# A decoder layer on one core: no clearing of semaphores between stages, scale and shift moved to the gathered rows, the first gather in the routing block, row transposes ahead of the others

## The chip, the core and the metric

The kernel runs on one core of a Trainium2 chip. Its time is in device microseconds (us), from the start to the end of one execution; lower is better. The engines are TensorE (PE), VectorE (DVE), ScalarE (ACT), GpSimd (POOL) and SyncE (SP, which only issues transfers). 16 DMA engines move the data.

## The reference, cut to what matters

One layer over 512 tokens of width 2048, all in float32: a mixer, a layer norm, a mixture of experts with an embedding beside it, and a second layer norm.

```python
mix = hybrid_mixer(h, w_in, ..., w_out)          # SSD heads and top-k attention, one output projection
h   = layer_norm(ALPHA * h + mix, ln1_g, ln1_b)  # (x - mean) * rstd * g + b
ffn = grouped_moe(h, router_w, router_b, w_gate, w_up, w_down)
#   router: sigmoid(h @ router_w); best group of 4 experts, top 2 in it; 32 experts in all
#   expert e, on the rows sent to it: (silu(x @ w_gate[e]) * (x @ w_up[e])) @ w_down[e]
#   every token: sum of its two experts' rows, weighted
ple = sigmoid(h @ ple_gate_w) * (p @ ple_w)
out = layer_norm(ALPHA * h + ffn + ple, ln2_g, ln2_b)
```

## The kernel before

The work stands in five blocks, one after the other. A block gives each engine its own program; engines meet inside it by semaphores, and at its end all of them meet. Nothing but the written order sets what an engine does next.

**Projection** (`run_projection`, to 693 us). `x @ w_in` in panels of 512 columns, every operand split into a high and a low part, with attention and convolution between the panels. At its end GpSimd stores the last panels of z (`store`, L751) and waits for these stores; ScalarE waits for the store of the convolved part (L547).

**Mixer and routing** (`run_mix`, 702 to 964 us). The SSD scan and the output projection, 16 chunks of `w_out` in two halves. Then the first layer norm and the routing, tile by tile (a tile t is 128 tokens, there are 4):

- ScalarE writes `h[:, t] = (h - mean) * rstd` (L1233, semaphore `normed`).
- TensorE transposes that (`turn_tile`, L1065); ScalarE and VectorE write it to `hT` with gain and bias of the norm (`out_of_psum`), which lie along the partitions there. The router's product reads `hT` (`logit_parts`).
- TensorE transposes `hT` back (`turn_back`, L1074), four units of four transposes a tile, through four PSUM banks. ScalarE copies each unit into `h` (L1246, `back_out`), and unit u+4 waits for the copy of unit u. SyncE stores each tile of `h`, now with gain and bias, to `scr.h1` (L983).
- VectorE picks groups and experts. TensorE counts rows by expert (L1126) behind `turn_back` of tiles 0 to 2 in its order, then come ranks and block starts, `turn_back(3)`, and the table of tokens by expert (L1144). VectorE turns that into `slot_token` (L1445, `tokens_ready`) and `slot_pair`, then works out the gates and `over_info`, to L1459. GpSimd writes index patterns (L1472 to L1483) that VectorE waits for in the middle of the projection.

SyncE's order at the end of this block is: first down weights, first gate and up weights (L971, 8 MB, once the last product is done), the stores of `h`.

**Experts** (`run_moe`, 964 to 2015 us). 32 experts in a loop, each on up to 64 rows. The weights of one expert are 12 MB and have one buffer: two gate and up chunks `gu`, two down chunks `dn`. SyncE loads a chunk for the next expert when TensorE has used it (L1597, L1607), and after every fourth expert a slice of the embedding's weights, 2.25 MB in pieces of 1 KB (L1611, L1612). In one turn e of the loop

- TensorE: hidden product (L1539, 64 records), `turn_hidden` (L1547, after ScalarE's copy `both_sb`, L1729), one tile of the embedding product (L1653, L1657), `turn_x` for expert e+1 (L1530, 8 transposes, after the gather has landed), down product (L1554, 32 records).
- ScalarE: `both_sb`, two sigmoids, the transposed rows out of PSUM (`x_from_psum`, L1569, two copies), the down product out of PSUM (L1742).
- VectorE: `token_copy` for block e+1, the products that make `hid_sb`, the embedding's part, `pair_copy` for e once half of the down product is out.
- GpSimd: gather of the rows of block e+1 (L1806) once `token_copy` is done, scatter of expert e's result to `scr.yt` (L1812) once its down product is out. So the gather for e+1 stands behind the scatter of e-1.

The first gather is issued in this block, after `token_copy(0)` and after VectorE has cleared `xg` (L1769); a row that an expert doesn't fill is not fetched. At the end ScalarE waits for the last scatters (L1748).

**Result** (`run_result`, to the end). The second layer norm: gain and bias are spread over the partitions by TensorE (L1878), the two expert rows of every token are loaded, added and normalised.

`clear_semaphores` (L1952) runs after the projection and after the experts: GpSimd clears all semaphores in one range, then all engines meet once more.

## Time and profile before

| | us |
|---|---|
| median of 3 runs | 2068.19 (2068.08 to 2069.63) |
| the profiled execution's own time | 2066.77 |
| its span in the trace | 2065.3 |

| engine | busy us | share of the span |
|---|---|---|
| TensorE matmul | 1907.4 | 92% |
| TensorE weight load | 1221.3 | 59% |
| VectorE | 581.4 | 28% |
| ScalarE | 470.8 | 23% |
| GpSimd | 109.0 | 5% |

The page also cuts the span into 40 slices of 51.6 us: busy tenths of each engine, the granted clock of TensorE in tenths (PEclk), the busy share of the DMA engines and the GB/s that they moved. In the first 20 slices the DMA engines are at two to eight tenths, in the next 18 at nine or more and at 416 to 428 GB/s. In the timelines a row is one instruction or some alike ones merged (xN): start, duration, engine, line of the kernel, what it writes and reads, and in brackets how long the engine was idle before it and who ended that. "DMA to landing" is the time from a transfer's issue to its completion.

### The profile page before, as it was taken

To read this page: it belongs to the slowest core of one execution; us is meant where nothing else is said; L and a number is where in the kernel's file an instruction comes from. 1 tells how busy PE (TensorE), PEld (TensorE's weight loads), DVE (VectorE), ACT (ScalarE), POOL (GpSimd) and SP (SyncE) were. 2 spreads that over 40 slices of the span, in tenths; PEclk is the share of its full clock that TensorE was granted. 3 is DMA by queue.
4 is the path that set the end of the run, shared out by engine and by line. 5 is a ranking of instruction groups with operands and counts; after the bars stand their busy time and mean duration, and the time that the engine had idled before them with its cause. 6 is when DMAs were issued, how large, how long until landed. Compare 5 with 4: busy or idle time off the path is not lost. (4 is left out here: it accounts for less than half of the span.)

```text
span 2065.3 us, 23448 instructions
## 1 busy us (share of the span) xinstructions
PE 1907.4 (92%) x9103; PEld 1221.3 (59%) x9103; DVE 581.4 (28%) x1073; ACT 470.8 (23%) x770; POOL 109.0 (5%) x149
## 2 busy tenths in 40 slices
PE   7999999999999799996999998999989999999982
PEld 6777777877788677774545444454444544444440
DVE  3223335864565274754000000000000000000007
ACT  3223332223333454233111010110101101011013
POOL 0000000000000000000000000000000000000000
PEclk9999999999999999997999999999999999999995
DMA  6333333432333442536899999999999999999955
GB/s 240 102 113 112 112 112 105 149 106 88 132 132 122 176 141 72 179 116 265 366 418 417 428 417 428 427 419 427 418 427 428 417 427 418 426 428 416 427 213 244
DMA packets 113327, 568.55 MB, mean 275 GB/s; under 512 B 17876, under 2 KB 36992, under 8 KB 85632
## 3 DMA queue, kind: packets, MB, share of 16 engines
q1 hardware_dynamic: 95602, 524.91, 63.3%
q0 software_dynamic: 14864, 35.68, 4.7%
q10 hardware_dynamic: 2816, 7.37, 1.0%
q8 instruction: 28, 0.46, 0.1%
q14 instruction: 17, 0.14, 0.0%
HBM read 546.38 MB, written 38.83 MB: 283 GB/s over the span
## 5 line engine op out<-in xcount | busy, mean ns | idle before, releaser
L1539 PE MATMUL mbank<-gu,xT 128*64 128x512 f32 x2048 | 455.7, 602 | 32.3 <-DMA gu<-in_w_up 31.6
L1539 PEld LDWEIGHTS mbank<-gu,xT 128*64 128x64 f32 x2048 | 150.7, 139 | 332.6 <-issue 306.5
L312 PE MATMUL bank<-xhi,whi 128*128 128x512 f32 x704 | 283.6, 403 | 6.4 <-issue 5.3
L312 PE MATMUL bank<-xlo,whi 128*128 128x512 f32 x704 | 276.1, 392 | 0.0
L312 PE MATMUL bank<-xhi,wlo 128*128 128x512 f32 x704 | 275.7, 392 | 0.0
L1554 PE MATMUL mbank<-dn,hid_sb 128*64 128x512 f32 x1024 | 226.8, 595 | 0.0
L1653 PE MATMUL mbank<-gain,hT 128*128 128x256 f32 x1024 | 226.3, 379 | 0.0
L1653 PEld LDWEIGHTS mbank<-gain,hT 128*128 128x128 f32 x1024 | 192.4, 190 | 24.8
L567 DVE TENSOR_TENSOR wlo<-raw,whi 128x2048 fp32r<-128x2048 f32 x53 | 121.4, 2292 | 178.2 <-ACT whi L424 178.0
L1777 DVE TENSOR_TENSOR act_sig<-mbank,act_sig 128x256 f32<-128x256 f32 x32 | 13.6, 425 | 556.8 <-ACT act_sig L1731 556.8
L312 PEld LDWEIGHTS bank<-xhi,whi 128*128 128x128 f32 x704 | 133.1, 189 | 46.0 <-issue 19.8
L312 PEld LDWEIGHTS bank<-xlo,whi 128*128 128x128 f32 x704 | 133.0, 189 | 29.0
L1554 PEld LDWEIGHTS mbank<-dn,hid_sb 128*64 128x64 f32 x1024 | 70.7, 137 | 131.8 <-issue 127.9
L312 PEld LDWEIGHTS bank<-xhi,wlo 128*128 128x128 f32 x704 | 133.2, 189 | 25.6
L424 ACT ACTIVATE whi<-raw 128x2048 fp32r<-128x2048 f32 x53 | 101.6, 1916 | 166.8 <-PE bank L312 113.6
L1729 ACT ACTIVATE both_sb<-mbank 128x512 f32<-128x512 f32 x32 | 19.1, 597 | 464.7 <-PE mbank L1539 464.7
L1812 POOL DMA_INDIRECT scratch_yt<-y_out,pair x32 | 32.2, 1007 | 958.3 <-ACT y_out L1742 958.3
L1742 ACT ACTIVATE y_out<-mbank 128x512 f32<-128x512 f32 x64 | 38.2, 597 | 185.2 <-PE mbank L1554 185.2
L1782 DVE TENSOR_TENSOR sig_emb<-mbank,sig_emb 128x256 f32<-128x256 f32 x32 | 13.6, 425 | 209.4 <-PE mbank L1657 209.4
L1001 PE MATMUL obank<-whi,att_hi 128*128 128x512 f32 x128 | 55.2, 432 | 9.6 <-DVEq L1321 9.6
L1733 ACT ACTIVATE sig_emb<-mbank 128x256 f32<-128x256 f32 x32 | 12.3, 385 | 208.8 <-PE mbank L1653 208.8
L630 DVE SCALAR_TENSOR_TENSOR score<-relu,iws_pass,score 128x128 f32<-128x128 f32 (+3 forms) x64 | 35.3, 552 | 81.2 <-ACT relu L490 77.9
(316 smaller groups left out, 1938.1 us busy)
## 6 DMA issues: line engine op xcount, KB each, us to landing
dn<-in_w_down SPq DMA_DIRECT2D x64, 2048.0 KB, 15.5
gu<-in_w_gate SPq DMA_DIRECT2D x64, 2048.0 KB, 17.8
gu<-in_w_up SPq DMA_DIRECT2D x64, 2048.0 KB, 22.3
raw<-in_w_in SPq DMA_DIRECT2D x52, 1024.0 KB, 5.0
raw<-in_w_out SPq DMA_DIRECT2D x16, 1024.0 KB, 5.2
gain<-in_ple_gate_w SPq DMA_DIRECT2D x8, 2048.0 KB, 16.6
fy<-scratch_yt SPq DMA_DIRECT2D x8, 1024.0 KB, 11.6
scratch_qkT<-stage POOLq DMA_DIRECT2D x16, 256.0 KB, 3.9
```

The costliest lines, as they stand in the source:

```text
L312: last = pe.matmul(acc[t][:], b[:, kk, cut], a[:, kt, :], start=first, stop=final)
L424: act.activation(whi[c % SPLIT_SLOTS][:], raw[:, c], ACT.Copy).then_inc(hi_ready, 1)
L567: dve.tensor_tensor(wlo[s][:], raw[:, c], whi[s][:].bitcast(FP32), ALU.subtract).then_inc(split_ready, 1)
L630: dve.scalar_tensor_tensor(out=score[q][:], in0=relu[:, n % 2, 0:width(q)], scalar=iws_pass[:, q, hh:hh + 1], in1=score[q][:], op0=ALU.mul ...
L1001: last = pe.matmul(acc[t][:], a, b[:, kk, :], start=(not final and kk == 0 and j == 0), stop=(final and kk == KC - 1 and j == 2))
L1539: last = pe.matmul(hid[side * CAP:(side + 1) * CAP, :], xT[:, kt, :], gu[j][:, side, kk, :], start=(kt == 0), stop=(kt == DK - 1))
L1554: last = pe.matmul(down[b][half * CAP:(half + 1) * CAP, :], hid_sb[:, c * FC + f, :], dn[c][:, f, half * HW + b * PW:half * HW + (b + 1) * ...
L1653: last = pe.matmul(gate_bank[:, 0:UW], keep.hT[:, kt, t * P:(t + 1) * P], pg[:, kt, :], start=(kt == 0), stop=(kt == DK - 1))
L1729: act.activation(both_sb[:], hid[:], ACT.Copy).then_inc(hid_out, 1)
L1742: act.activation(y_columns(i % 2, b), down[b][:], ACT.Copy).then_inc(y_out_ready, 1)
L1777: dve.tensor_tensor(act_sig[:], gate_turned, act_sig[:], ALU.mult).then_inc(half_ready, 1)
L1812: pool.indirect_dma_start(out=half_pairs, out_offset=bass.IndirectOffsetOnAxis(ap=pair[i][:, 0:1], axis=0), in_=y_out[i][:], in_offset=Non ...
```

## The change

Eight edits, most of them in the two middle blocks:

1. `clear_semaphores` is gone. After the projection the spent semaphores are cleared one by one by GpSimd at the start of the next block. The waits for stores at the ends of the projection and of the experts go too; whoever reads the data waits instead.
2. `h` is stored as normalised rows, without gain and bias, as soon as `normed` says so (still behind the gate and up loads in SyncE's order). ScalarE's copy of the turned back rows into tile t waits for that store, since it writes the same place.
3. Gathered rows get gain and bias when they leave PSUM after the transposes: half 0 by VectorE in two operations, half 1 by ScalarE in eight. `x_out` becomes one semaphore for each half.
4. The first gather is issued by GpSimd at the end of the routing block, after `tokens_ready` and the four stores. `xg` is cleared there by GpSimd.
5. The first slice of the embedding's weights is loaded at the end of the routing block.
6. In the expert loop `turn_x` stands directly behind the hidden product, ahead of `turn_hidden`, and ScalarE's part of it ahead of the first sigmoid.
7. `p_in` is loaded later and lies elsewhere; two loads bring gain and bias by partition (`x_gain`).
8. Semaphores of one kind are merged (`passed`, `marked`, `mpassed`) and `parts` and `below` share another buffer.

```diff
             def _(sp):
+                sp.wait_ge(keep.xbc_stored, keep.xbc_stores)
                 sp.dma_start(xbc[:, XT:CT, :], src[:, 0:bc, :]).then_inc(xbc_here[0], 16)
...
+                for t in range(TT):
+                    sp.wait_ge(keep.z_stored[t], keep.z_stores)
                 sp.dma_start(z[:], scr.zT.rearrange("(i p) n -> p i n", p=P)).then_inc(z_here, 16)
...
                 for t in range(TT):
-                    sp.wait_ge(back_out, (t + 1) * (DK // 4))
-                    sp.dma_start(scr.h1[t * P:(t + 1) * P, :], h[:, t, :]).then_inc(h_stored, 16)
-                sp.wait_ge(h_stored, 16 * TT)
+                    sp.wait_ge(normed, t + 1)
+                    sp.dma_start(scr.h1[t * P:(t + 1) * P, :], h[:, t, :]).then_inc(h_stored[t], 16)
+                sp.dma_start(pg, ple_gate_w[0].rearrange("(k p) n -> p k n", p=P)[:, :, 0:UW]).then_inc(keep.emb_here, 16)
+                sp.dma_start(keep.pw[:], ple_w[0].rearrange("(k p) n -> p k n", p=P)[:, :, 0:UW]).then_inc(keep.emb_here, 16)
...
                     act.wait_ge(turned_back, u + 1)
+                    if u % (DK // 4) == 0:
+                        act.wait_ge(h_stored[t], 16)
                     act.activation(h[:, t, cols], turn[u % 4][:], ACT.Copy).then_inc(back_out, 1)
...
             def _(pool):
+                for s in keep.spent:
+                    pool.sem_clear(s)
...
                 pool.wait_ge(y_lo, XT)
+                pool.memset(keep.xg[:], 0.0).then_inc(filled, 1)
...
+                pool.wait_ge(filled, 11)
+                for t in range(TT):
+                    pool.wait_ge(h_stored[t], 16)
+                pool.wait_ge(tokens_ready, 1)
+                pool.indirect_dma_start(out=keep.xg[:], out_offset=None, in_=scr.h1.rearrange("t (h c) -> (t h) c", h=2),
+                                        in_offset=bass.IndirectOffsetOnAxis(ap=keep.slot_token[:, 0:1], axis=0),
+                                        bounds_check=2 * SEQ - 1, oob_is_err=False).then_inc(keep.x_here, 16)
...
+        def x_by_vector(dve, done, count):
+            own, source, gains = x_parts(0)
+            every = (P, 2, KG // 2, CAP)
+            dve.tensor_tensor(own, source, gains[0].unsqueeze(3).broadcast_to(every), ALU.mult).then_inc(x_scaled, 1)
+            dve.wait_ge(x_scaled, count)
+            dve.tensor_tensor(own, own, gains[1].unsqueeze(3).broadcast_to(every), ALU.add).then_inc(done, 1)
+
+        def x_by_scalar(act, done):
+            own, source, gains = x_parts(1)
+            for h in range(2):
+                for kk in range(KG // 2):
+                    last = act.activation(own[:, h, kk], source[:, h, kk], ACT.Identity, bias=gains[1][:, h, kk:kk + 1],
+                                          scale=gains[0][:, h, kk:kk + 1])
+            last.then_inc(done, 1)
...
                             hidden(pe, j).then_inc(gu_used, 1)
+                        pe.wait_ge(x_here, 16 * (e + 2))
+                        turn_x(pe, x_turned, free=e + 1)
                         pe.wait_ge(hid_out, 1 + e + 1)
                         pe.wait_ge(act_ready, e + 1)
                         turn_hidden(pe).then_inc(hid_turned, 1)
                         embedding(n, i)
 
-                        pe.wait_ge(x_here, 16 * (e + 2))
-                        turn_x(pe, x_turned, free=2 * e + 1)
                         pe.wait_ge(act_ready, 1 + e + 1)
...
                         act.activation(both_sb[:], hid[:], ACT.Copy).then_inc(hid_out, 1)
+                        act.wait_ge(x_turned, 2 * (e + 1) + 2)
+                        x_by_scalar(act, x_out[1])
                         act.wait_ge(hid_turned, e + 1)
...
                         dve.wait_ge(x_turned, 2 * (e + 1))
                         token_copy(dve, e + 1, token_ready)
+                        dve.wait_ge(x_turned, 2 * (e + 1) + 1)
+                        x_by_vector(dve, x_out[0], e + 2)
                         dve.wait_ge(sig_ready, e + 1)
...
-            clear_semaphores()
+            still_used = [*keep.z_stored, keep.xbc_stored, *keep.pool_loads]
+            keep.spent = [s for s in taken if all(s is not u for u in still_used)]
```

## Rows read from the trace of the kernel before

**Rows 1.** Stretches: us, busy PE, PEld, DVE, ACT, POOL; then PEclk, DMA share, GB/s.

```profile
1022.70:1053.60 30.90, 30.16 (x146) 15.08 (x144) 2.01 (x6) 3.64 (x7) 2.01 (x2) 1.00 1.01 421
1270.00:1278.00 8.00, 5.36 (x18) 1.75 (x20) 0.00 (x0) 0.00 (x0) 0.00 (x0) 0.79 1.02 429
```

**Rows 2.** TensorE's waits, 986 to 2016 us: total us, times, longest.

```profile
PE mbank L1539 <- DMA gu<-in_w_up: 31.6, 13, 3.8
PE mbank L1547 <- ACT both_sb L1729: 22.3, 32, 0.7
```

**Rows 3.** SyncE's DMA issues in order: start us, us, line, what.

```profile
702.24 0.37 SPq L945 DMA_DIRECT2D xbc<-scratch_xbcT  x1
...
964.03 0.38 SPq L1611 DMA_DIRECT2D gain<-in_ple_gate_w  x1
...
985.18 0.36 SPq L1597 DMA_DIRECT2D gu<-in_w_gate  x1
...
1016.04 0.33 SPq L1597 DMA_DIRECT2D gu<-in_w_gate  x1
...
2016.44 0.29 SPq L1862 DMA_DIRECT2D gain<-in_ln_g  x1
```

**Rows 4.** TensorE in order: start us, us, line, idle before and releaser.

```profile
973.17 1.94 PE L1530 MATMUL mbank<-ident,xg 128*128 128x128 f32 x8 [14.12 <-DMA xg<-scratch_h,token]
975.80 14.77 PE L1539 MATMUL mbank<-gu,xT 128*64 128x512 f32 x58 [0.69 <-ACT xT L1569]
...
1008.80 13.90 PE L1539 MATMUL mbank<-gu,xT 128*64 128x512 f32 x64
...
1272.64 3.62 PE L1539 MATMUL mbank<-gu,xT 128*64 128x512 f32 x10 [3.61 <-DMA gu<-in_w_up]
```

**Rows 5.** GpSimd in order, same columns.

```profile
693.90 0.54 POOL L755 DMA_DIRECT2D scratch_zT<-stage  x1 [2.18 <-DMA scratch_zT<-stage]
715.67 1.05 POOL L1469 TENSOR_TENSOR xdec<-xdt,to_end 128x512 f32<-128x512 f32 x1 [21.23 <-DVE xdt L1261]
...
966.43 1.12 POOL L1806 DMA_INDIRECT xg<-scratch_h,token  x1 [126.75 <-DVE xg L1769]
...
1011.84 1.02 POOL L1806 DMA_INDIRECT xg<-scratch_h,token  x1 [0.30 <-issue]
...
2008.07 1.00 POOL L1812 DMA_INDIRECT scratch_yt<-y_out,pair  x1 [28.52 <-ACT y_out L1742]
```

**Rows 6.** Landing of gathers: all 33, those issued at 1011.84 and at 1230.14.

```profile
DMA to landing us min/median/max: 3.1/14.5/15.2
...
DMA to landing us min/median/max: 15.2/15.2/15.2
...
DMA to landing us min/median/max: 7.0/7.0/7.0
```

**Rows 7.** ScalarE in order, same columns.

```profile
919.28 2.91 ACT L1226 ACTIVATE hT<-obank,turned_gain 128x128 f32<-128x128 f32 x8 [3.93 <-PE obank L1065]
...
940.88 5.98 ACT L1246 ACTIVATE h<-obank 128x512 f32<-128x512 f32 x12
...
1989.47 0.60 ACT L1729 ACTIVATE both_sb<-mbank 128x512 f32<-128x512 f32 x1 [13.14 <-PE mbank L1539]
```

**Rows 8.** Landing of the h stores issued at 942.97; at 944.93 and 946.89.

```profile
DMA to landing us min/median/max: 6.7/6.7/6.7
...
DMA to landing us min/median/max: 7.2/7.4/7.6
```

**Rows 9.** TensorE in the routing block, same columns.

```profile
939.89 5.72 PE L1074 MATMUL obank<-ident,hT 128*128 128x128 f32 x48
947.95 0.41 PE L1126 MATMUL obank<-ones,sel 128*32 128x1 f32 x8 [2.34 <-DVE sel L1412]
```

**Rows 10.** VectorE in the routing block, same columns.

```profile
959.70 0.21 DVE L1445 TENSOR_TENSOR slot_token<-pair_row,late 128x47 int32<-128x47 f32 x1
...
963.39 0.14 DVE L1459 CAST over_info<-ends 1x1 int32<-1x1 f32 x1
```

More of the change, by code:

```diff
@@ L212, in conv_count @@
             return 2 * CONV_TAPS * (t // 2 + 1) - 1 + t % 2
+        keep.z_stored, keep.z_stores = stored, 16 * (LAST + 1 - CONV_PANELS)
+        keep.xbc_stored, keep.xbc_stores = conv_stored, 16 * (1 + CONV_PANELS)
+        keep.pool_loads = [iq_here, heads_here]
         with nc.Block() as block:
@@ L795, in _ @@
                     store(ZX[0] + CONV_PANELS + n, lambda t: scr.zT[n * PW + t * P:n * PW + (t + 1) * P, :])
-                for t in range(TT):
-                    pool.wait_ge(stored[t], 16 * (LAST + 1 - CONV_PANELS))
 CAP = 64
@@ L874, in run_mix @@
             sem("mv_ready"), sem("var_ready"), sem("root_ready"), sem("rstd_ready"), sem("shift_ready")
-        normed, h_stored = sem("onormed"), sem("h_stored")
+        normed, h_stored = sem("onormed"), [sem(f"h_stored{t}") for t in range(TT)]
         rw = sb("router_sb", [P, DK, N_EXP])
@@ L1525, in turn_x @@
                 if free is not None:
-                    pe.wait_ge(x_out, free + half)
-                pe.sem_inc(mpassed_pe, 1)
+                    pe.wait_ge(x_out[half], free)
+                pe.sem_inc(mpassed, 1)
                 for kk in range(KG // 2):
@@ L1565, in pair_copy, with x_parts @@
                             else keep.slot_pair[:, block:block + 1]).then_inc(done, 1)
-        def x_from_psum(act, half, done):
+        def x_parts(half):
             own = xT[:].rearrange("p (h j k) n -> p j h k n", h=2, j=2)[:, half]
-            act.activation(own, turn[half][:, :].rearrange("p (k h n) -> p h k n", h=2, n=CAP), ACT.Copy).then_inc(done, 1)
+            gains = [keep.x_gain[:, n].rearrange("p h (j k) -> p j h k", j=2)[:, half] for n in range(2)]
+            return own, turn[half][:, :].rearrange("p (k h n) -> p h k n", h=2, n=CAP), gains
+        def x_by_vector(dve, done, count):
[11 more added lines that the diff above has]
+            last.then_inc(done, 1)
         def y_columns(i, b):
@@ L1612, in embedding @@
                     sp.dma_start(pw[:], ple_w[0].rearrange("(k p) n -> p k n", p=P)[:, :, cols]).then_inc(emb_here, 16)
-                embedding(0)
                 with sp.Fori(0, TURNS - 1) as n:
@@ L1666, in _ @@
                             if j == 0:
-                                pe.wait_ge(x_out, 2 * (e + 1))
+                                for half in range(2):
+                                    pe.wait_ge(x_out[half], e + 1)
                                 pe.wait_ge(hid_out, e + 1)
                             hidden(pe, j).then_inc(gu_used, 1)
+                        pe.wait_ge(x_here, 16 * (e + 2))
+                        turn_x(pe, x_turned, free=e + 1)
                         pe.wait_ge(hid_out, 1 + e + 1)
@@ L1693, in _ @@
                 pe.wait_ge(y_out_ready, DN_BANKS * (N_EXP + 1))
-                pe.wait_ge(x_out, 2 * (N_EXP + 1))
+                for half in range(2):
+                    pe.wait_ge(x_out[half], N_EXP + 1)
                 pe.sem_inc(ov_down, 1)
@@ L1701, in _ @@
                         pe.wait_ge(ov_here, 16 * OV_DMAS * (b + 1))
-                        pe.wait_ge(ov_x_out, 2 * (b + 1))
+                        for half in range(2):
+                            pe.wait_ge(ov_x_out[half], b + 1)
                         for j in range(GU_CHUNKS):
@@ L1720, in _ @@
                 act.sem_inc(ov_y_out, DN_BANKS)
-                for half in range(2):
-                    act.wait_ge(x_turned, half + 1)
-                    x_from_psum(act, half, x_out)
+                act.wait_ge(x_turned, 2)
+                x_by_scalar(act, x_out[1])
                 def turn_of(n):
@@ L1733, in turn_of @@
                         act.activation(sig_emb[:], gate_bank[:, 0:UW], ACT.Sigmoid).then_inc(emb_sig, 1)
-                        for half in range(2):
-                            act.wait_ge(x_turned, 2 * (e + 1) + half + 1)
-                            x_from_psum(act, half, x_out)
                         if i >= 2 or not isinstance(n, int):
@@ L1746, in _ @@
                     turn_of(n)
-                for i in range(2):
-                    act.wait_ge(y_stored[i], STORED * (N_EXP // 2))
                 over = blocks_beyond(act)
                 with act.If(over > 0):
+                    for i in range(2):
+                        act.wait_ge(y_stored[i], STORED * (N_EXP // 2))
                     with act.Fori(0, over) as b:
-                        for half in range(2):
-                            act.wait_ge(ov_turned, 2 * b + half + 1)
-                            x_from_psum(act, half, ov_x_out)
+                        act.wait_ge(ov_turned, 2 * b + 2)
+                        x_by_scalar(act, ov_x_out[1])
                         act.wait_ge(ov_hidden, b + 1)
@@ L1767, in _ @@
                 dve.sem_inc(emb_done, 1)
-                token_copy(dve, 0, token_ready)
-                dve.memset(xg[:], 0.0).then_inc(xg_cleared, 1)
+                dve.wait_ge(x_turned, 1)
+                x_by_vector(dve, x_out[0], 1)
                 with dve.Fori(0, TURNS) as n:
@@ L1863, in _ @@
                 sp.dma_start(rows[0:1, 1, :], ln_b).then_inc(rows_here, 16)
+                for stored, count in keep.y_stored:
+                    sp.wait_ge(stored, count)
                 for t in range(TT):
@@ L1980, in decoder_layer @@
             with ExitStack() as own:
+                keep.p_in = allocate(own, "p_in", [P, TT, PLE])
+            with ExitStack() as own:
                 keep.wsm_raw = allocate(own, "wsm_raw", [P, DK, SMALL])
@@ L2001, in decoder_layer @@
                     keep.z = allocate(own, "z", [P, XT, SEQ])
-                with ExitStack() as own:
-                    keep.p_in, keep.parts = allocate(own, "p_in", [P, TT, PLE]), allocate(own, "parts", [P, SEQ])
                 keep.gain = allocate(above, "gain", [P, 2, D])
```

102 lines of the change are left out of this document (53 added, 49 removed).

## The prediction

> **What bounds the kernel now.** I began with the page's slices. TensorE is at nine tenths in nearly all of them; the DMA engines are at nine tenths or more only in the second half, where the experts' weights stream in. The stretches by window say how tight the two are there: in the 30.9 us of one expert TensorE is busy 30.16 us and the DMA share is 1.01 [rows 1]. The waits of TensorE in that loop come next: 31.6 us in all for weights, in 13 places, and 0.7 us in each of 32 experts for ScalarE's copy of the hidden product [rows 2]. An expert with no wait for weights takes 30.85 us (1016.04 less 985.18 in SyncE's issues) [rows 3], but from 991.9 (975.80 plus 16.06) to 1989.5, the ends of the first and the last hidden product [rows 4, 7], the loop needs 997.6 us for 31 experts, 32.2 each. So the weights set the pace on average, and TensorE has little to give: 31.6/31 = 1.0 us an expert, plus the 0.7 us.
>
> Then I followed one expert in time. Its hidden product is 64 records, 13.90 us from 1008.80, and ends at 1022.70 [rows 4]. GpSimd issues the gather of the next expert's rows at 1011.84, behind the scatter of the expert before [rows 5], and it lands 15.2 us later, at 1027.0 [rows 6]. Today nobody minds: the transposes of those rows stand behind the embedding product, just ahead of the down product.
>
> **Row transposes first.** The change puts `turn_x`, and its wait for the gather, directly behind the hidden product. Nothing moves the gather forward: `token_copy` still stands behind `pair_copy` on VectorE, and the gather behind the scatter on GpSimd. So TensorE would stand from 1022.7 to 1027.0, 4.3 us. The 33 gathers have a median of 14.5 us; of the 31 issued in the loop 6 took 6.2 to 7.0 us, as the one at 1230.14 with 7.0, beside the 1 KB packets of an embedding load [rows 6]; the others took 13.2 to 15.2. From gather issue to end of hidden product there are 10.9 us (1022.7 less 1011.84), so the wait is 3.4 to 4.3 us. I take 4.2, near the first experts' value, since a later TensorE thins the weight queue to what it is there. I count it for 30 experts: the embedding load would be issued against an almost empty queue and end before the gather starts, and only the last expert, with no gate and up loads behind its gather, goes free. At the least it is 24 experts at 3.4 us.
>
> Behind that wait in TensorE's order stand `turn_hidden`, the embedding, and the down product, whose end lets SyncE load the next down weights. The order gives something back: the 0.7 us for ScalarE's copy is hidden behind the transposes [rows 2].
>
> An idle TensorE also loses clock. Four stretches of 8 us in the loop have a granted clock of 0.79, 0.21 x 8 = 1.7 us lost in each (the first is shown [rows 1], behind a wait for weights of 3.61 us [rows 4]); the others follow waits of 2.15 to 3.48 us, and no other stretch lost any. About half of the longer waits cost clock. A wait of 4.2 us is longer than any of them (longest 3.8 [rows 2]), so I take 1.2 us for each, between 0 and 1.7.
>
> Sum over the loop: 30 x (4.2 - 0.7 + 1.2) = 141 us, less the last expert's 0.7, less the 31.6 us of waits for weights that disappear because TensorE is now later than the weights, less 4 x 1.7 = 6.8 us of clock lost after them: **+102 us**. An expert then takes 30.85 + 4.7 = 35.55 us; with the weights' pace of 32.2 the DMA engines would stand some 3 us in each, so they hide none of it.
>
> The gather is where a page can be weighed. Alone, before the weights start again, the second gather landed in 3.1 us; beside the weights, in 15.2 [rows 6]. The Trainium skill (DMA: Bandwidth & Descriptors, Anatomy of one DMA) fits a GpSimd-issued DMA as 2.0 us plus its bytes over 436 GB/s, which for the 0.5 MB of 128 rows of 4 KB is an estimate of 3.2 us. By it the gather would be there over 7 us ahead of the transposes and the loop would gain instead of losing; the trace agrees only for the gather that ran alone. The same page (Queues, rings and completion order) says that each DMA engine takes turns between the queues that have work, a packet at a time, which fits the slow one.
>
> **Scale and shift on gathered rows.** ScalarE gets 8 small operations in place of one and VectorE two of 128x512. Eight of 128x128 with scale and bias took 2.91 us [rows 7]; I take 2.5 for eight half as wide (bounds 1.6 and 2.9). In the loop they lie beside the embedding product and cost nothing, as ScalarE is busy for 3.64 of 30.9 us [rows 1]; before the first expert they are on the path.
>
> **Storing normalised rows, and the first gather.** Now ScalarE overwrites tile t of `h` with the turned back rows only when tile t has been stored. The stores stay behind the 8 MB of gate and up loads in SyncE's order, so issuing them earlier moves no landing: the first store landed 6.7 us after 942.97, at 949.7, and the second 7.4 us after 944.9, at 952.3 [rows 8]. ScalarE made its 12 copies from 940.88 in 5.98 us, 0.5 each [rows 7]; now the eighth ends at 952.3 + 2.1 = 954.4. TensorE's 48 transposes (939.89, 5.72 us) use the banks these copies empty, and the counting product at 947.95 stands behind them [rows 9]. It starts at 955 to 957.3, depending on the clock (the transposes that are left take twice the time at the lower level): 7 to 9.3 us late, I take 8.5. All of VectorE's routing hangs on it. The tokens, ready at 959.91 [rows 10], come at 968.4. If the stores cost nothing this term is 0.
>
> The gather then goes out about 0.95 us later (between 0 and 2.4; today it is issued 2.4 us after its block starts, at 966.43, with two small VectorE operations in between [rows 3, 5]), at 969.35: the first gather itself is 3 us later than today. There is a second catch. Where a block ends with a GpSimd DMA, the next begins late: 693.90 to 702.24 and 2008.07 to 2016.44, 8.34 and 8.37 us after the last such DMA was issued [rows 3, 5]. The routing block, whose GpSimd issues nothing today, is followed 0.5 us after VectorE's last result (963.53 to 964.03) [rows 3, 10]. I take that ending as GpSimd's own, and give the clearing and its second barrier 1.2 of the 8.35 us. So the expert block starts 7.15 us after the gather, at 976.5, in place of 964.03. Transposes 1.94 us [rows 4], ScalarE 2.5, and 0.2 between: hidden product at 981.2 against 975.80 [rows 4], **+5.4 us**. Bounds: with no delay by stores and none by the block's end, 964.1 + 4.6 = 968.7, -7.1; with 9.3 and 2.9, +6.6.
>
> **No clearing between stages.** Two borders have it. By the above each keeps its 7.15 us behind the last GpSimd DMA and loses 1.2; the removed waits for stores end inside that time. At the first border the clearing returns as some 95 single instructions on GpSimd, whose first work in the block is at 13 us after its start (715.67 against 702.24) [rows 3, 5]; unless one takes over 0.14 us they are hidden, else the first states come late. **-1.2 and -1.2 us**, bounds -4 and +1 each. At the last border the broadcasts start with the block, so they gain that and no more.
>
> **Small edits.** Clearing `xg` on GpSimd comes ahead of VectorE's wait at the end of normalising, where TensorE has the rest of a panel to work on, so nothing; without that cover it costs the clearing, 1 us. Two small loads more and `p_in` later: used 30 us on. Loading embedding 0 early: it was hidden before.
>
> **Sum.** 102 + 5.4 - 1.2 - 1.2 = **+105 us**. The profiled execution took 2066.8 us (span 2065.3 us), 1.4 below the median of 2068.2, so 2171.8 there and **2173 us** as a median. Bounds of the loop: 24 x 3.4 - 30 x 0.7 - 38.4 = +22, and 30 x (4.3 - 0.7 + 1.7) - 39 = +120; with the start's +6.6 and nothing gained at the borders, +127.
>
> **Rivals.** (a) *The wait is there but smaller*: the queue of weights runs empty now and then and gathers slip through, or the clock holds. Against it: the first three gathers in the loop ran with the thinnest queue and took 15.0 to 15.2. With 3.4 us and no clock lost the loop is +25 to +45, the total 2095 to 2115, say 2105; chance 0.17. (b) *The loop stays bound by weights*: a gather that lands within 10.9 + 1.7 = 12.6 us of its issue costs nothing, because 1.7 us an expert is TensorE's slack (1.0 and 0.7); the wait for rows only takes the place of that for weights. This needs gathers like the six fast ones. Then the start's +5.4, the borders' -2.4 and -2.1 for the last three experts, which today run without waits, leave +0.9: 2069, no change; chance 0.05. (c) *The other side, faster*: as (b), and the stores land before ScalarE wants its tiles, so that the first gather really lies inside the routing block. Then the gather is at 960.85, the block at 968.0, the hidden product at 972.6: -3.2, and with -4.5 as before -7.7: 2060.5. It decides at the same 12.6 us; chance 0.08. (d) The first gather doesn't do what it says, the block's end giving back its lead, is part of my forecast; by itself it is worth 7 us at most.
>
> **How the numbers follow.** Forecast 2173 with 0.70, mine from 2130 to 2195; (a) 0.17, (b) 0.05, (c) 0.08. The range that should hold 8 in 10 goes from 2095 to 2195: it takes in (a) and the bounds above, and leaves out (b), (c) and a little at both ends. A measurement here tells a change from none at about 0.2%, 4 us. Faster by more than that: 0.08; within: 0.05; slower: 0.87.
>
> **What would show it.** Right: in the loop a wait of TensorE of about 4 us ahead of `turn_x`, released by the gather's landing, in nearly every expert; waits for weights gone; SyncE's gate loads some 35.5 us apart; DMA share near 0.9; granted clock below 1.00 in most stretches. The counting product near 956, the first expert block some 7 us after the gather's issue. Wrong: gathers landing before the hidden product ends, periods still near 32 us, ScalarE's copies of `h` not waiting for stores, or the expert block starting at 964 in spite of the gather.

## The result: 2092.6 us, 1.3% slower than before

The changed kernel takes 2092.6 us (median; 2089.55 to 2105.22), the kernel before 2068.1 beside it: a ratio of 1.0131, 95% interval 1.0088 to 1.0173. The prediction said slower, and named the right mechanism, but made it +105 us; it is +24, and 2092.6 lies just below the range of 2095 to 2195. The profiled execution, the fastest of four, took 2089.55 us, span 2088.0 against 2065.3; the parts below are its parts, and add up to +22.7 us. Three kernels further down have the same order and the same late gather, and their profiled loops take 1027.4 to 1032.3 us, not 1021.5, with 62.5 to 66.9 us of waits for rows in 19 or 20 experts. How much of that is the kernel and how much the single execution is not shown; the changed kernel's own four runs are up to 15.7 us apart.

The expert loop first. The stretches of the changed kernel (us, busy PE, PEld, DVE, ACT, POOL, then PEclk, DMA share, GB/s): the loop between the ends of the first and the last hidden product, and two short stretches in it.

```profile
992.78:2014.26 1021.48, 962.77 (x4466) 487.79 (x4465) 105.14 (x248) 152.48 (x403) 62.59 (x62) 0.96 0.99 412
1087.00:1090.50 3.50, 3.17 (x14) 3.11 (x15) 1.38 (x2) 1.19 (x5) 0.00 (x0) 0.51 1.02 435
1254.00:1261.00 7.00, 5.49 (x19) 4.98 (x20) 2.08 (x4) 2.74 (x9) 0.00 (x0) 0.52 1.02 432
```

All waits of TensorE in that loop, and the landing of the gathers in it:

```profile
PE mbank L1550 <- DMA xg<-scratch_h,token: 58.7, 18, 4.7
...
DMA to landing us min/median/max: 7.3/12.6/15.5
```

The loop has grown from 997.6 us [rows 4, 7] to 1021.5. The waits for weights and for ScalarE's copy [rows 2] are gone; one kind is left, the one the change adds: 18 waits for gathered rows, 58.7 us. The DMA share fell from 1.01 to 0.99: TensorE's order, not the weights, now holds some experts up. The same stretch of the kernel before:

```profile
991.86:1989.47 997.61, 944.30 (x4464) 470.86 (x4464) 62.23 (x186) 113.03 (x217) 62.67 (x62) 0.99 1.01 422
```

Two experts of the changed kernel in order of time. The first has its rows in time, the second waits (start us, us, engine, line, what, then the idle time before it and its releaser; the weight loads of TensorE are left out):

```profile
1042.99 1.01 POOL L1847 DMA_INDIRECT xg<-scratch_h,token  x1 [0.30 <-issue]
...
1053.83 1.16 PE L1550 MATMUL mbank<-ident,xg 128*128 128x128 f32 x8
1053.94 0.60 ACT L1768 ACTIVATE both_sb<-mbank 128x512 f32<-128x512 f32 x1 [13.14 <-PE mbank L1559]
...
1238.59 1.00 POOL L1853 DMA_INDIRECT scratch_yt<-y_out,pair  x1 [27.76 <-ACT y_out L1780]
1239.89 1.01 POOL L1847 DMA_INDIRECT xg<-scratch_h,token  x1 [0.30 <-issue]
...
1250.84 0.60 ACT L1768 ACTIVATE both_sb<-mbank 128x512 f32<-128x512 f32 x1 [13.14 <-PE mbank L1559]
...
1255.51 1.95 PE L1550 MATMUL mbank<-ident,xg 128*128 128x128 f32 x8 [4.72 <-DMA xg<-scratch_h,token]
```

Both gathers are issued 10.9 us ahead of the end of the hidden product, as before [rows 5]. That of 1042.99 landed after 8.2 us and costs nothing; that of 1239.89 after 15.5, and TensorE stood 4.72 us. Behind it the eight transposes take 1.95 us, not 1.16: the clock has fallen to its lower level, 0.52 from 1254 to 1261. There are 14 such stretches in the loop, 3.4 or 6.8 us long, against 4 before [rows 1].

So the loop is taken apart like this. An expert that waits for nothing takes 30.09 us (30.85 before, the difference is the copy that is now hidden), 31 of them 932.8. With 58.7 of waits that makes 991.5. The other 30.0 I put down to the clock, 2.1 us for each of the 14 stretches: seven of 3.4 us and seven of 6.8 us at half the clock can cost 36 us at most. Before: 31 x 30.85 = 956.4, 31.6 of waits, 9.6 left for clock and the rest.

| loop, 31 experts | predicted | measured |
|---|---|---|
| waits for rows | 30 x 4.2 = 126 | 18, in all 58.7 |
| clock lost behind them | 30 x 1.2 = 36 | 30.0 |
| ScalarE's copy hidden | -21.7 | -23.6 |
| waits for weights gone | -31.6 | -31.6 |
| clock lost before, and the rest | -6.8 | -9.6 |
| sum | +102 | +23.9 |

Start and borders in the changed kernel, same columns: first border, routing, first expert, last border.

```profile
695.47 0.54 POOL L757 DMA_DIRECT2D scratch_zT<-stage  x1 [2.17 <-ACT stage L451]
700.91 0.37 SPq L946 DMA_DIRECT2D xbc<-scratch_xbcT  x1
...
949.29 2.07 ACT L1257 ACTIVATE h<-obank 128x512 f32<-128x512 f32 x4 [9.67 <-DMA scratch_h<-h]
955.51 0.41 PE L1135 MATMUL obank<-ones,sel 128*32 128x1 f32 x8
...
966.55 0.21 DVE L1455 TENSOR_TENSOR slot_token<-pair_row,late 128x47 int32<-128x47 f32 x1
967.72 1.12 POOL L1501 DMA_INDIRECT xg<-scratch_h,slot_token  x1 [128.47 <-DVE slot_pair L1456]
970.24 0.14 DVE L1469 CAST over_info<-ends 1x1 int32<-1x1 f32 x1
971.79 1.94 PE L1550 MATMUL mbank<-ident,xg 128*128 128x128 f32 x8 [5.81 <-PEq L940]
973.76 2.47 ACT L1603 ACTIVATE xT<-mbank,x_gain 128x64 f32<-128x64 f32 x8 [12.33 <-PE mbank L1550]
976.49 16.29 PE L1559 MATMUL mbank<-gu,xT 128*64 128x512 f32 x64 [2.77 <-ACT xT L1603]
...
2032.14 1.00 POOL L1853 DMA_INDIRECT scratch_yt<-y_out,pair  x1 [27.77 <-ACT y_out L1780]
2039.08 0.29 SPq L1900 DMA_DIRECT2D gain<-in_ln_g  x1
```

ScalarE's first copy back stands 9.67 us for the stores, and the counting product runs at 955.51 in place of 947.95 [rows 9]. The gather is issued at 967.72, and the block ends about 4 us later, not 7.15: the row transposes start at 971.79, and the hidden product at 976.49, +0.7 against before [rows 4]. That +0.7 is a sum of three: the projection's last store came 1.6 us later in this execution (695.47 against 693.90 [rows 5]), the border behind it is 2.9 us shorter (5.44 against 8.34), and from the block's first transfer to the hidden product it takes 2.0 us more (275.6 against 273.6). The end, from the last hidden product on, is 2.1 us shorter (73.7 against 75.8). Together 23.9 + 0.9 - 2.1 = +22.7, the difference of the spans.

### The profile page after: what moved, and what is told of

Its sections match the earlier page's. It is cut to its first block and busy times, and to the rows that moved or that the text cites. A ratio compares the mean times of both kernels' runs of the same rounds, so it can differ in the third digit from the quotient of the medians.

```text
span 2088.0 us, 23683 instructions
## 1 busy us (share of the span) xinstructions
PE 1925.3 (92%) x9103; PEld 1238.0 (59%) x9103; DVE 626.0 (30%) x1137; ACT 512.7 (25%) x968; POOL 109.8 (5%) x150
## 5 line engine op out<-in xcount | busy, mean ns | idle before, releaser
L1559 PE MATMUL mbank<-gu,xT 128*64 128x512 f32 x2048 | 447.3, 595 | 2.8 <-ACT xT L1603 2.8
L1690 PE MATMUL mbank<-gain,hT 128*128 128x256 f32 x1024 | 241.4, 396 | 0.0
L1690 PEld LDWEIGHTS mbank<-gain,hT 128*128 128x128 f32 x1024 | 204.3, 203 | 29.3
L1595 DVE TENSOR_TENSOR xT<-mbank,x_gain 128x512 f32<-128x512 f32 x33 | 22.8, 692 | 547.2 <-PE mbank L1550 547.2
L1550 PE MATMUL mbank<-ident,xg 128*128 128x128 f32 x264 | 48.2, 340 | 64.5 <-DMA xg<-scratch_h,token 58.7
L1603 ACT ACTIVATE xT<-mbank,x_gain 128x64 f32<-128x64 f32 x264 | 81.6, 415 | 97.0 <-PE mbank L1550 97.0
L1550 PEld LDWEIGHTS mbank<-ident,xg 128*128 128x128 f32 x264 | 39.5, 204 | 91.3 <-issue 91.3
## 6 DMA issues: line engine op xcount, KB each, us to landing
gu<-in_w_gate SPq DMA_DIRECT2D x64, 2048.0 KB, 11.6
```

The lines of the kernel that those rows point to most:

```text
L1550: last = pe.transpose(turn[half][:, kk * P:(kk + 1) * P], xg[:, start:start + KG * (P - 1) + 1:KG], k.ident[:])
L1559: last = pe.matmul(hid[side * CAP:(side + 1) * CAP, :], xT[:, kt, :], gu[j][:, side, kk, :], start=(kt == 0), stop=(kt == DK - 1))
L1595: dve.tensor_tensor(own, source, gains[0].unsqueeze(3).broadcast_to(every), ALU.mult).then_inc(x_scaled, 1)
L1603: last = act.activation(own[:, h, kk], source[:, h, kk], ACT.Identity, bias=gains[1][:, h, kk:kk + 1], scale=gains[0][:, h, kk:kk + 1])
L1690: last = pe.matmul(gate_bank[:, 0:UW], keep.hT[:, kt, t * P:(t + 1) * P], pg[:, kt, :], start=(kt == 0), stop=(kt == DK - 1))
```

## The experiments

The theory (A): the loss is the wait for gathered rows in front of the transposes, and the clock behind it. The first rival (S): it is the scaling of the rows, ten operations an expert in place of two, or another part of the change.

### The order undone, and the order alone

```diff
 # changed kernel; ScalarE's and VectorE's parts move with it
                         hidden(pe, j).then_inc(gu_used, 1)
-                        pe.wait_ge(x_here, 16 * (e + 2))
-                        turn_x(pe, x_turned, free=e + 1)
...
                         embedding(n, i)
+                        pe.wait_ge(x_here, 16 * (e + 2))
+                        turn_x(pe, x_turned, free=e + 1)
```

> The changed kernel with the row transposes and the scaling of their result back behind the embedding product. Theory A (the loss is the wait for gathered rows directly behind the hidden product, and the clock lost behind it): the 18 waits for rows (58.7 us) go, about 13 waits for weights come back, the loop from the first to the last hidden product takes about 998 us as before, not 1021.5; with the start at +0.7 and the end at -1.4 the kernel is at 2065 to 2070. Rival S (the ten scaling operations an expert, or other parts of the change, cost the time): it stays at 2085 or more, since all of these are still there.

Measured: 2066.2 us, 0.9991 of before (0.9981 to 1.0000). TensorE's waits in its loop:

```profile
PE mbank L1559 <- DMA gu<-in_w_up: 28.8, 13, 3.7
PE mbank L1567 <- ACT both_sb L1768: 22.3, 32, 0.7
```

The rows' waits are gone, and the list is that of the kernel before [rows 2], with every other part of the change in place; the loop is 999.7 us. The second run makes the same move in the kernel before and changes nothing else.

> The kernel before with the order alone changed: row transposes, and ScalarE's two copies of them, directly behind the hidden product; no scaling of gathered rows, clearing and first gather as before. Theory A: about 18 waits for rows, 50 to 65 us in all, loop about 1021, kernel 2088 to 2096. Rival S: few of the 24 us, 2068 to 2078.

Measured: 2096.2 us, 1.0133 (1.0116 to 1.0150).

```profile
PE mbank L1530 <- DMA xg<-scratch_h,token: 66.9, 19, 4.4
```

The order alone costs as much as the whole change. Its loop took 1032.3 us, more than the 1021 that I expected, with 19 waits and 66.9 us, not 50 to 65. S has fallen: the scaling, the clearing and the first gather together don't show in the loop.

### The same order with the rows there in time

```diff
 # changed kernel: VectorE in the loop
                         x_by_vector(dve, x_out[0], e + 2)
+                        dve.wait_ge(x_turned, 2 * (e + 2))
+                        token_copy(dve, e + 2, token_ready)
...
 # GpSimd, ahead of the loop and in it (VectorE copies the tokens of block 1 ahead of its loop)
+                pool.wait_ge(token_ready, 1)
+                gather(x_here)
-                        pool.wait_ge(token_ready, e + 1)
+                        pool.wait_ge(token_ready, 1 + e + 1)
                         gather(x_here)
```

> The changed kernel with its order kept, but the gather for expert e+2 issued as soon as the rows of e+1 are transposed, so about 28 us ahead of its use instead of 11. Theory A: no wait for rows; an expert needs 30.1 us of TensorE, less than the weights' pace of about 32, so waits for weights come back with 45 to 65 us in all and some clock lost, loop 990 to 1000, kernel 2058 to 2068. Rival Q (a transpose directly behind the hidden product costs by itself, whatever the gather does): 2080 or more. Rival L (a gather further ahead only shares the queue longer and lands later than 28 us, or slows the weights by as much): waits for rows or weights as large as now, 2085.

Measured: 2061.0 us, 0.9971 (0.9959 to 0.9982): faster than both kernels. The loop takes 995.5 us at a DMA share of 1.01. Its waits and its gathers:

```profile
PE mbank L1559 <- DMA gu<-in_w_up: 39.8, 25, 4.4
...
DMA to landing us min/median/max: 9.7/10.3/11.5
```

No transposes wait; TensorE waits for weights again, 39.8 us, somewhat less than the 45 to 65 I expected. So the transposes cost nothing where they stand, only their wait did. The gathers bring a surprise: 10.3 us, not 14.5, though more weights are queued when they are issued.

### Why 18 waits and not 30

The prediction counted a wait for nearly every expert. Theory B: a gather's landing hangs on the weights queued with it, and a stalled TensorE asks for no weights, so that the queue runs down and the next gather slips through. From the issues and the packets of the changed kernel I worked out how many MB of weights were still queued as each gather was issued: of the 11 with under 2.6 MB ten landed in 7.3 to 8.2 us (one in 11.6), of the 19 others all but two in 11.9 to 15.5 (the last gather, with no weights behind it, aside). From an expert without a stall to the next the queue grows by some 0.3 MB (2.41 to 2.73 MB from 1144.4 to 1174.5 us), since in 30.09 us the DMA engines move a little less than an expert needs; a stall takes it away again. Behind each of the seven embedding loads in the loop 3.8 to 5.3 MB are queued, and those seven gathers all take 14.3 to 15.5 us. The 2.6 MB hold for this kernel and are no rule: in the kernel before, the gather of 1011.84 had 2.58 MB queued and took 15.2 us [rows 6]. Two runs push the queue to either side.

```diff
 # changed kernel, half of the down weights
-                        sp.dma_start(dn[j][:], rows).then_inc(dn_here[j], 16)
+                        sp.dma_start(dn[j][:, 0:FC // 2], rows[:, 0:FC // 2]).then_inc(dn_here[j], 16)
 # changed kernel, 1 MB of gate weights copied to scratch behind the down weights
+        more = scr.zT[0:4 * P, :]
...
+                    sp.wait_ge(more_here, 16 * (e - 1) + 16)
+                    sp.dma_start(more, wg[e, 0:4 * P, :]).then_inc(more_here, 16)
```

> The changed kernel, loading only half of the down weights of experts 1 to 31 (the output is not the reference's): a sixth fewer bytes an expert, so that the weights need some 27 us an expert and the queue is often empty when the gather is issued. Theory A (a gather's landing time is the weights queued with it): gathers land in 3 to 9 us instead of 14.5, under the 10.9 us they have; no wait for rows, no wait for weights, an expert 30.1 us, loop 933 to 940, kernel about 2000 to 2008. Rival G (the gather is slow by itself or by its issue): it still lands in some 14 us, waits for rows of 3 to 4 us in most experts, kernel 2040 or more.

Measured: 2002.2 us, 0.9685 (0.9669 to 0.9701).

```profile
PE mbank L1550 <- DMA xg<-scratch_h,token: 3.1, 7, 0.7
...
DMA to landing us min/median/max: 3.1/4.7/11.5
```

> The changed kernel with 1 MB more to load for each expert from 1 on, behind its down weights (a copy of gate weights to scratch that nobody reads). It tests why only 18 of 31 experts waited for rows. Theory B (a gather is slow when more than some 2.6 MB of weights are queued as it is issued, and a stall lets that queue run down to 2.4 MB, so that the next one is quick): the queue no longer runs down, nearly all 30 gathers land in 14 to 15.5 us, TensorE waits 3 to 4.5 us for rows in 26 or more experts, 90 to 125 us in all. The bytes need 2.5 us more an expert than the 32.1 of now, 34.6; the loop is 1075 to 1110. Rival P (quick and slow gathers alternate by something else, the pair of y_out buffers, the embedding or the scatter): quick gathers stay, some 18 waits for rows, and the rest of the time is waits for weights.

Measured: 2222.0 us, 1.0744 (1.0727 to 1.0760).

```profile
PE mbank L1552 <- DMA xg<-scratch_h,token: 158.1, 30, 6.1
...
DMA to landing us min/median/max: 15.5/16.0/16.9
...
992.83:2148.56 1155.73, 997.61 (x4466) 518.11 (x4465) 105.15 (x248) 152.46 (x403) 62.59 (x62) 0.91 0.95 392
```

With less to load the gathers are late by next to nothing: seven waits of at most 0.7 us, where every fourth gather took 10.9 to 11.5 us. With more to load all 30 are late, by 4.7 to 6.1 us, and P has fallen. This second kernel is what the prediction described, a wait in every expert but the last and DMA engines that stand still in between (share 0.95); but I had expected 90 to 125 us of waits and a loop of 1075 to 1110, and it is 158 and 1156. The gathers are slower than I took them to be (16.0 us, not 14 to 15.5), and the clock loses again 2.2 us behind each: (1155.7 - 932.8 - 158.1) / 30.

### What makes a gather take 14.5 us

Theory B doesn't explain the 10.3 us of the early gathers. What differs there is what stands ahead of them on GpSimd: the early gather is alone, the others are issued 1.3 us behind a scatter. One run swaps the two, at nearly the same place in time.

```diff
 # early gather as above, but the token copy at the end of the down product
-                        token_copy(dve, e + 2, token_ready)      # behind the row transposes
...
+                        dve.wait_ge(x_turned, 2 * (e + 2))
+                        dve.wait_ge(y_out_ready, DN_BANKS * (e + 2))
+                        token_copy(dve, e + 2, token_ready)
                         pair_copy(dve, e, i % 2, pair_ready)
```

> The changed kernel with the two GpSimd transfers of an expert in the other order: the gather for expert e+1 is issued at the end of the down product, just ahead of the scatter of expert e-1, not 1.3 us behind it. It comes some 12 us ahead of the end of the hidden product, in place of 10.9. Theory K (a gather takes 14.5 us because it stands behind 0.5 MB of scatter in GpSimd's queue and both share the DMA engines with the weights; a GpSimd transfer that stands first takes 10.2 us, as the scatters do in every kernel here and the gathers of the early kernel do): the gathers land in 10 to 11.5 us and the scatters in some 14; no wait for rows, waits for weights back, loop 993 to 1000, kernel 2058 to 2066. Rival W (the 14.5 us come from the weights' queue alone, whatever stands ahead of the gather on GpSimd): gathers land in 13.5 to 14.5 us still, waits for rows of 1.5 to 2.5 us in a dozen or more experts, the loop at 1003 or more, kernel 2068 to 2080.

Measured: 2065.0 us, 0.9991 (0.9982 to 1.0001). GpSimd in its loop, the landing of the gathers and that of the scatters, and TensorE's waits:

```profile
1040.15 1.02 POOL L1848 DMA_INDIRECT xg<-scratch_h,token  x1 [27.76 <-DVE pair L1584]
1041.47 1.00 POOL L1854 DMA_INDIRECT scratch_yt<-y_out,pair  x1 [0.31 <-issue]
...
DMA to landing us min/median/max: 6.5/10.2/10.9
...
DMA to landing us min/median/max: 6.4/14.4/15.4
...
PE mbank L1559 <- DMA gu<-in_w_up: 42.2, 25, 4.4
```

The two have changed places in their landing as in their order: the first of the pair takes 10.2 us, the second 14.4. Of the 14.5 us that the prediction took as the gather's, some 4 were the scatter's ahead of it. W has fallen. Both causes are needed: a second transfer in GpSimd's queue beside a full queue of weights is late (14.5), the first in it is in time (10.2), and beside a thin queue both are. The loop is 995.8 us, as with the early gather. By the medians the kernel is 4 us slower than that one; the profiled executions are 6.1 us apart, 2.5 of them ahead of the first hidden product's end and 3.4 behind the last one's (77.0 us to the end against 73.6), where a gather that nobody needs is issued just ahead of the last scatter.

The Trainium skill (DMA: Bandwidth & Descriptors, Queues, rings and completion order) says that each DMA engine takes turns between the queues that have work for it, a packet at a time. Of the queues of SyncE and ScalarE the same section of the Trainium skill says that each DMA engine takes what stands in its part of the queue in order. The landings fit the first, and GpSimd's queue behaves like the second: 3.0 us alone, 10.2 beside the weights, 14.4 behind another transfer of the same queue. They don't show the packets' turns themselves.

### The start

```diff
 # changed kernel: stores of h from SyncE to GpSimd
                 for t in range(TT):
-                    sp.wait_ge(normed, t + 1)
-                    sp.dma_start(scr.h1[t * P:(t + 1) * P, :], h[:, t, :]).then_inc(h_stored[t], 16)
+                    pool.wait_ge(normed, t + 1)
+                    pool.dma_start(scr.h1[t * P:(t + 1) * P, :], h[:, t, :]).then_inc(h_stored[t], 16)
```

> The changed kernel, with the four stores of the normalised rows issued by GpSimd as each tile is normed (911.3, 914.0, 925.6 and 931.0 us), not by SyncE behind the 8 MB of gate and up loads. Theory D (the 7.6 us by which the counting product is late are ScalarE's wait for those stores, and nothing else of the change): the copies back start within 1 us of the first transposes, the counting product runs near 948, the tokens are there near 959.5, the first hidden product ends near 985.5 instead of 992.8. The loop stays as it is (1021), so the kernel gains 6 to 8 us on the changed one: 2083 to 2087. Rival: GpSimd's stores are as slow beside the weights as SyncE's, or they push the weights back: counting product at 955 or later, no gain.

Measured: 2087.3 us, 1.0102 (1.0069 to 1.0134). The interval overlaps that of the changed kernel; the trace is sharper. ScalarE's copies back, the counting product and the first hidden product:

```profile
936.65 5.98 ACT L1254 ACTIVATE h<-obank 128x512 f32<-128x512 f32 x12
...
943.73 0.41 PE L1132 MATMUL obank<-ones,sel 128*32 128x1 f32 x8 [2.35 <-DVE sel L1420]
...
966.89 16.33 PE L1559 MATMUL mbank<-gu,xT 128*64 128x512 f32 x64 [2.79 <-ACT xT L1603]
```

No copy waits for a store: twelve in one run, as before [rows 7]. The hidden product begins 9.6 us earlier than in the changed kernel; 2.9 of it this execution had already at the start of the block (698.00 against 700.91), so 6.7 are the stores'. D holds for the start. It had the loop stay at 1021 us as well, and there it misses: this execution's loop took 1028.9, with 19 waits and 64.9 us, so that the total shows little of the gain. With the transposes behind the embedding, where the profiled loops differ little (999.7 and 999.2), moving the stores is worth 6 to 7.5 us (2066.2 to 2058.7, or 2.2 and 8.2 below the kernel before as measured beside each).

> The changed kernel with the first gather back in the expert block (token copy by VectorE, then the gather), all else as changed. It tests the term of the block's end. In the changed kernel the expert block began 3.9 us after the gather's issue, where GpSimd's drain ended, and 1.2 us after VectorE's last operation. Theory E (a drain behind a gather is about 3.9 us, and lies beside VectorE's last 2.5 us): without it the block begins 0.5 us after VectorE, near 970.8, the gather is issued 2.4 us later, near 973.2, and lands 3.0 us later, 976.2: the first row transposes come 4.4 us later than the 971.8 of the changed kernel, and the first hidden product ends near 997.2. Rival F (the gather's lead is given back at the block's end, as the prediction had it): no difference, or up to 1 us.

Its edit: the first gather and its token copy stand in the expert block again. Measured: 2097.0 us, 1.0139 (1.0123 to 1.0155).

```profile
965.07 0.21 DVE L1455 TENSOR_TENSOR slot_token<-pair_row,late 128x47 int32<-128x47 f32 x1
...
974.66 1.94 PE L1546 MATMUL mbank<-ident,xg 128*128 128x128 f32 x8 [10.16 <-DMA xg<-scratch_h,token]
```

From the tokens to the first row transposes 9.6 us, in the changed kernel 5.2 (966.55 to 971.79): the moved gather is worth 4.4 us, as E had it, not nothing (F); the total, 2097.0 against 2092.6, differs by as much, but the intervals overlap. The first hidden product ended at 995.0, not 997.2, since this execution had its tokens 1.5 us earlier.

### What is left when all is put together

Three runs have the stores on GpSimd. They differ in the gather (early, or behind the scatter) and in the place of the row transposes.

> Both: the gather issued right behind the transposes of the rows before, and the stores of normalised rows on GpSimd. If the two effects are independent: 2061.0 less 6 to 8, 2053 to 2056. If the loop is at the pace of the weights counted from when they start, so that an earlier start of TensorE is only waited away again (the first weights are there before, but the DMA engines are the bound from expert 1 on): gain of 0 to 3 us, 2058 to 2061.

> The early gather and the stores on GpSimd of the best kernel so far (2053.7 us), but with the row transposes back behind the embedding product. It asks whether transposes first is worth anything once the rows are there in time. Theory W (the loop is at the pace of the weights, 1.01 of the DMA engines, so TensorE's 0.7 us an expert is only turned into waits for weights): within 3 us of it, 2051 to 2057. Rival T (TensorE sets the time, and 0.7 us in each of 31 experts come back as 22 us or a good part of it): 2062 or more.

> Row transposes back behind the embedding product, stores on GpSimd, and the gather where the change has it, behind the scatter, issued 11 us ahead of the end of the hidden product. Theory W: gathers of 14.5 us land 1.6 us and more ahead of the transposes at their old place, so nothing waits for them, and only the start gains: 2066.2 less 6 to 8, 2057 to 2061. If the early gather is worth something by itself, by the weights' queue being shared at another time, the kernel is over 2 us slower than the one with both.

| gather | row transposes | us | ratio to before | loop |
|---|---|---|---|---|
| early | first | 2053.7 | 0.9933 (0.9919 to 0.9947) | 995.3 |
| early | behind the embedding | 2057.9 | 0.9965 (0.9951 to 0.9978) | 997.9 |
| behind the scatter | behind the embedding | 2058.7 | 0.9966 (0.9952 to 0.9980) | 999.2 |

The effects add: the early gather with the stores moved is 7 us better than without (2061.0 to 2053.7), as expected of independent ones, and it beats both kernels by 0.7% and more. Transposes first are worth 4 us once the rows are there (the intervals 0.9919 to 0.9947 and 0.9951 to 0.9978 only just part): less than the 22 of T, a little more than the 3 that W allowed. All three loops run at the weights' pace; the 0.7 us an expert become waits for weights, 38.6 us in 25 places in the best kernel against 28.9 in 10 with the transposes late and the gather early. The early gather alone, with the transposes late, brings nothing that shows (2057.9 against 2058.7).

## Why the prediction was off

- **The wait for rows.** Place and cause of one wait were right, and nearly its size: 10.9 us from issue to the end of the hidden product, waits of 3.0 to 4.7 in 14 of the 18 places, 3.3 on average where 4.2 was taken. The step that failed is the count, "I count it for 30 experts", with its reason "a later TensorE thins the weight queue to what it is there". The queue gets thinner than at the first experts, and a thin queue lets the next gather land in 7.5 us. The term was 126 us and is 58.7: twelve waits fewer (50 us), and smaller ones (17). Rival (a), "gathers slip through", is what happened; against it stood only that the first three gathers "ran with the thinnest queue and took 15.0 to 15.2". Counted from issues and packets as above, that is a misreading: they had 2.6 to 3.0 MB of weights queued, and five of the six gathers that landed in 6.2 to 7.0 us [rows 6] had 1.7 to 2.4 MB. Those five also ran beside the 1 KB packets of an embedding load, and which of the two let them through is not shown; but the first three gathers were no test of (a).
- **The gather's 15 us** were taken as a property of the gather beside weights. The scatters in the same trace, one place ahead in the same queue, land in 10.2 us; the line of the kernel before for its 31 scatters in the loop shows it:

```profile
DMA to landing us min/median/max: 6.2/10.2/11.2
```

- **The gather's bytes.** The prediction took 0.5 MB for a gather and estimated 3.2 us from that. A row that an expert doesn't fill is not fetched, and the packets of the second gather of the changed kernel, 48 of them rows of 4 KB, carry 0.20 MB (GpSimd's queue from 975.2 to 978.4: packets, MB, share of the DMA engines' time):

```profile
q0 software_dynamic: 144, 0.20, 23.0%
```

So the estimate's closeness to the 3.0 and 3.1 us measured is partly luck. It was no term of the sum.

- **The clock.** 1.2 us for each wait, measured 2.1; 30 waits against 14 that cost clock. Too low for one and too many of them: that the term is about right in all (36 and 30.0) is luck.
- **What the loop gives back**: -60 predicted, -64.8 measured.
- **The stores.** The counting product was to come near 956 and came at 955.51; the tokens were there at 966.8 and not 968.4. The granted clock was at its higher level from 953.9 to 964.2, when the transposes that were left ran (16 in 1.97 us, the same 16 in 3.7 us at the lower level in the kernel before).
- **The block's end.** "I take that ending as GpSimd's own" was right in kind and wrong in size: in these traces it differs with what GpSimd issued last. Behind a scatter the next block starts 6.9 us later (2032.14 to 2039.08), behind the gather 4.1, and VectorE's last work covers 2.7 of these. So the hidden product starts 9.7 us behind the tokens, not 12.8 (981.2 less 968.4) as predicted, and from the block's own start the term is +2.0, not +5.4. The run with the gather back refutes rival (d), that the block's end gives the lead back.
- **The borders.** At the last one the issue comes 1.4 us sooner behind the scatter (8.37 to 6.94), near the 1.2 predicted. At the first it is 2.9 (8.34 to 5.44): that "the removed waits for stores end inside that time" doesn't fit; the 5.4 us stand in every trace here without the clearing and those waits, the 8.34 in both that have them. Which of the two gives how much is not shown, as no run has one of them alone. The single clears are hidden.
- **Scaling the rows** costs 2.47 us on ScalarE (2.5 predicted) and nothing in the loop.
- **The range.** Its lower end, 2095, lies above the prediction's own lower bound: +22 for the loop, with +5.4 and twice -1.2, is +25 or 2093, and the start's bound of -7.1 would take it lower. Rival (a) had 2095 to 2115 with no clock lost; the measured 2092.6 has more gathers in time than that, and clock lost all the same.

## What to carry to other kernels

A wait moved forward costs the rest of the landing time only while the queues stay as they were: the stall itself thins them, so its count has to be worked out from the queue after a stall, not from that of the kernel before. Ahead of such a move, issue the transfer as soon as its buffer is free, here behind the transposes that empty it; that turned +24 us into -7. And ask of a slow transfer what stands ahead of it in its own queue.

## What was not expected of the hardware

- A gather of 48 rows of 4 KB (0.20 MB) landed in 3.0 us alone. Beside weights at 422 GB/s the early gathers took 10.3 us in the median, 9.7 to 11.5, whether they moved 44 rows or 90; behind a scatter in the same queue 14.5.
- The clock behind a stall: in the changed kernel the three waits of up to 1.4 us cost none. Of the other 15 (2.3 to 4.7 us) 14 were followed by a stretch at the lower level, 6.8 us long behind each of the four that lasted 4.0 us or more, as behind all 30 (4.7 to 6.1 us) of the kernel with more weights. Each cost 2.1 to 2.2 us on top of the wait.
- The four stores of `h` took 25 to 29 us from SyncE's issue to landing behind 8 MB of weights, and 4.4 to 14.7 from GpSimd.
